# Head pairs across the array's halves in a dilated attention stage

**Profiler page.** How to read it: one execution, slowest core, us unless ns; L and a number is a source line. 1 busy time by engine, 2 the same in 40 slices (tenths; PEclk the granted TensorE clock), 3 DMA queues, 4 the chain that set the end, 5 groups by cost and what they waited for, 6 DMA issues and landing times.

```text
span 747.3 us, 16895 instructions; the slowest of 8 cores (739.9 to 747.3 us)
## 1 busy us (share of the span) xinstructions
PE 696.8 (93%) x5240; PEld 650.2 (87%) x5240; DVE 442.1 (59%) x1049; ACT 368.4 (49%) x804; POOL 178.0 (24%) x213
## 2 busy tenths in 40 slices
PE   0899999999989999999999999879999999999995
PEld 0799899998879999889898898679999999998995
DVE  5653344563553445655557457776867777679734
ACT  5433433333453265366556656754545545457532
POOL 0022222220001200000000002253534435358430
PEclk9999999999998999999999999988999999999999
DMA  8456995345782913514321401427030320202202
GB/s 238 131 190 212 273 329 190 134 149 158 245 251 84 299 65 135 152 32 143 93 81 37 155 22 57 137 103 295 26 114 22 135 109 28 114 23 86 87 1 80
DMA packets 38549, 97.44 MB, mean 130 GB/s; under 512 B 15464, under 2 KB 23936, under 8 KB 33200
## 3 DMA queue, kind: packets, MB, share of 16 engines
q1 hardware_dynamic: 38464, 96.37, 39.5%
HBM read 73.47 MB, written 23.28 MB: 129 GB/s over the span
## 4 chain that ended last, share of the span: by engine, by line
PE 74%; DVE 10%; DMA 5%; issue 4%; ACT 4%; POOL 3%; SPq 0%; DVEq 0%; ACTq 0%; POOLq 0%
PE z L1386 18%; PE z L1387 16%; PE z L1388 16%; DVE x_raw L1086 4%; PE g L1416 3%; DMA d_lo<-h_lo 3%; PE g L1446 3%; POOL h_lo L763 2%; PE sc L1473 2%; PE sc L1528 2%; PE o L1550 2%; PE g L1540 1%; PE sc L1457 1%; ACT h_hi L850 1%; DMA x_raw<-x 1%
## 5 line engine op out<-in xcount | busy, mean ns | idle before, releaser
L1386 PE MATMUL z<-h_hi,w_hi 128*128 128x256 f32 (+1 forms) x942 | 281.2, 299 | 14.1 <-POOL h_lo L763 7.2
L1387 PE MATMUL z<-h_lo,w_hi 128*128 128x256 f32 (+1 forms) x942 | 271.3, 288 | 0.0
L1388 PE MATMUL z<-h_hi,w_lo 128*128 128x256 f32 (+1 forms) x942 | 271.0, 288 | 0.0
L1386 PEld LDWEIGHTS z<-h_hi,w_hi 128*128 128x128 f32 x942 | 184.3, 196 | 23.7 <-issue 20.2
L1387 PEld LDWEIGHTS z<-h_lo,w_hi 128*128 128x128 f32 x942 | 184.6, 196 | 0.1
L1388 PEld LDWEIGHTS z<-h_hi,w_lo 128*128 128x128 f32 x942 | 184.1, 195 | 0.0
L1386 PE MATMUL z<-w_hi,h_hi 128*128 128x384 f32 (+1 forms) x272 | 95.0, 349 | 0.0
L1388 PE MATMUL z<-w_hi,h_lo 128*128 128x384 f32 (+1 forms) x272 | 91.7, 337 | 0.0
L1387 PE MATMUL z<-w_lo,h_hi 128*128 128x384 f32 (+1 forms) x272 | 91.6, 337 | 0.0
L774 POOL TENSOR_TENSOR l_i<-l_i,l_sq 128x256 f32<-128x256 f32 (+1 forms) x24 | 18.6, 794 | 188.5 <-DVE l_sq L1277 188.5
L763 POOL TENSOR_TENSOR h_lo<-x_raw,h_hi 128x1024 fp32r<-128x1024 f32 (+1 forms) x14 | 33.5, 2400 | 122.4 <-ACT h_hi L850 122.4
(11 more groups left out here) (275 smaller groups left out, 1214.4 us busy)
## 6 DMA issues: line engine op xcount, KB each, us to landing
h_hi<-d_hi SPq DMA_DIRECT2D x13, 1024.0 KB, 5.5
h_lo<-d_lo SPq DMA_DIRECT2D x13, 1024.0 KB, 8.2
w_big<-w SPq DMA_DIRECT2D x22, 512.0 KB, 5.0
x_raw<-x SPq DMA_DIRECT2D x15, 512.0 KB, 7.3
d_hi<-h_hi SPq DMA_DIRECT2D x7, 1024.0 KB, 8.0
d_lo<-h_lo SPq DMA_DIRECT2D x7, 1024.0 KB, 11.2
wo_raw<-wo SPq DMA_DIRECT2D x9, 512.0 KB, 4.1
d_v<-v_st SPq DMA_DIRECT2D x16, 192.0 KB
```

Source lines behind the costliest of these rows:

```text
L1386: mm(dst, a_hi, b_hi, start=start, stop=False)
L1387: mm(dst, a_hi, b_lo, start=False, stop=False)
L1388: return mm(dst, a_lo, b_hi, start=False, stop=stop)
```

**Timings so far.**

| | us |
|---|---|
| median of three runs | 749.67 (749.29 to 750.81) |
| the profiled execution | 748.83 |
| span of its slowest core, core 2 | 747.3 |
| spans of all cores | 739.9 to 747.3 |
| TensorE matmul busy (93% of the span) | 696.8 |
| VectorE busy (59%) | 442.1 |
| ScalarE busy (49%) | 368.4 |
| GpSimd busy (24%) | 178.0 |

**Task.**

```python
# A: six heads of width 64; every head evaluates three strided branches
DILATED = ((128, 1), (512, 4), (2048, 16))
scores = einsum('brnqhd,brnkhd->brnhqk', qb, kband) * (dh ** -0.5)
mx = max(where(valid, scores, -inf)); p = exp(scores - mx); l = sum(p)
o = einsum('brnhqk,brnkhd->brnqhd', p, vband) / l;  lse = mx + log(l)
o_a = sum(softmax(lse over branches) * o) * silu(g_A)
# B: causal convolution, gated linear recurrence.  C: HGRN2 with a matrix state per head
y = x + concat[o_a, o_b, o_c] @ W_out
```

**Change tried.** Two heads share a 128-row tile of queries and keys (64 rows each). The change handles them together, in 6 pairs with two parts each. The score matmuls of the two heads alternate, each with its own 64 rows and its own PSUM bank. VectorE scales the weights by the reciprocal of their sum before they are turned. For the values, the 64 value columns of each head stand in the array, writing to one half of the output's partitions each, and 128 turned weight columns stream. The result comes out already turned, so `a_o`, its turning and its gating step go; the gate multiplies the result directly.

```diff
-    for b in range(NBLK):
-        b0 = p2 + 5 * (b // 2) + 5 + 3 * (b % 2)
-        post[b0] += [("a4", b)] + ([("a1", b + 1)] if b + 1 < NBLK else [])
-        post[b0 + 1] += [("a6", b)] + ([("ax", b + 1)] if b + 1 < NBLK else [])
-    post[b0 + 2] += [("a8", 0)]
-    post[b0 + 4] += [("a8", 1)]
+    for n in range(NPR):
+        b0 = p2 + 6 + 5 * n
+        for at, step in enumerate((("a1", n, 0), ("a1", n, 1), ("ax", n), ("ar", n)), b0 - 4):
+            post[at] += [step]
+        for part in range(2):
+            post[b0 + 2 * part] += [("a4", n, part)]
+            post[b0 + 2 * part + 1] += [("a6", n, part)]
...
 # VectorE
-                STT(out=a_s[:], in0=SC[:, 0:SW], scalar=SCALE, in1=a_mask[:, b % QT, :], op0=ALU.mult, op1=ALU.add).then_inc(S["a_ev"], 1)
+                for x in range(2):
+                    STT(out=a_s[x][:, cols], in0=SC[:, x * 512:x * 512 + w], scalar=SCALE, in1=a_mask[:, n % QT, cols], op0=ALU.mult,
+                        op1=ALU.add).then_inc(S["a_ev"], 1)
...
+            elif k == "ar":
+                for x in range(2):
+                    b = 2 * s[1] + x
+                    dve.wait_ge(S["a_p"], b + 1)
+                    link(V.reciprocal(a_rl[:, b:b + 1], a_l[:, b:b + 1]))
+                    TS(a_s[x][:], a_s[x][:], a_rl[:, b:b + 1], None, ALU.mult).then_inc(S["a_pn"], 1)
...
-                TS(a_o[qt][:, h * HD:(h + 1) * HD], O[:, 0:HD], a_rl[:, b:b + 1], None, ALU.mult).then_inc(S["a_o"], 1)
+                TT(dst, O[:, 0:P].rearrange("p (r i) -> p r i", i=QI), dst, ALU.mult).then_inc(S["a_mix"], 1)
...
 # TensorE, scores
-                for k0 in range(0, NEAR, 512):
-                    k1 = min(k0 + 512, NEAR)
-                    mm(SC[:, k0:k1], q, knear[rows, c, k0:k1], start=True, stop=True)
-                for x in range(4):
-                    r = (qt * 4 + x) * 2
-                    ins = mm(SC[x * 32:(x + 1) * 32, NEAR:SW], q[:, x * 32:(x + 1) * 32],
-                             kfar[rows, c, r:r + 2, :].rearrange("p r i -> p (r i)"), start=True, stop=True)
+                halves = (slice(0, HD), slice(HD, P))
+                for x, rows in enumerate(halves):
+                    ins = mm(SC[:, x * 512:x * 512 + k1 - k0], qT[rows, c, qt * P:(qt + 1) * P], knear[rows, c, k0:k1], start=True, stop=True)
+                if part:
+                    for y in range(4):
+                        r = (qt * 4 + y) * 2
+                        for x, rows in enumerate(halves):
+                            ins = mm(SC[y * 32:(y + 1) * 32, x * 512 + k1 - k0:x * 512 + SW - k0], qT[rows, c, qt * P + y * 32:qt * P + (y + 1) * 32],
+                                     kfar[rows, c, r:r + 2, :].rearrange("p r i -> p (r i)"), start=True, stop=True)
...
 # TensorE, values
-                for j in range(NEAR // P):
-                    mm(O[:, 0:HD], a_pt[:, j, :], a_vn[:, j, :], start=j == 0, stop=False)
-                for x in range(4):
-                    rows = slice(x * 32, (x + 1) * 32)
-                    for a in range(2):
-                        ins = mm(O[rows, 0:HD], a_pt[:FC, 6 + a, rows], a_vf[:, (qt * 4 + x) * 2 + a, :], start=False, stop=a == 1)
+                for j in range(4 * part, min(4 * part + 4, NEAR // P)):
+                    for x, rows in enumerate(halves):
+                        ins = mm(O[rows, 0:P], a_vn[:, j, rows], a_pt[x][:, j % 4, :], start=j == 0, stop=False, skip_group_check=True)
+                if part:
+                    for y in range(4):
+                        cols = slice(y * 32, (y + 1) * 32)
+                        for a in range(2):
+                            for x, rows in enumerate(halves):
+                                ins = mm(O[rows, cols], a_vf[:, (qt * 4 + y) * 2 + a, rows], a_pt[x][:FC, 2 + a, cols], start=False, stop=a == 1,
+                                         skip_group_check=True)
```

More of the change, by code:

```diff
@@ L49 @@
 NBLK = NH * QT
+NPR = NCH * QT
+NFAR = 512
 SFAR = WIN - DILATED[1][0]
@@ L248, in plan @@
         post[pO + 11 + r] += [("s5", r)]
-    post[p2 + 2] += [("a1", 0)]
-    post[p2 + 3] += [("ax", 0)]
-    for b in range(NBLK):
-        b0 = p2 + 5 * (b // 2) + 5 + 3 * (b % 2)
-        post[b0] += [("a4", b)] + ([("a1", b + 1)] if b + 1 < NBLK else [])
-        post[b0 + 1] += [("a6", b)] + ([("ax", b + 1)] if b + 1 < NBLK else [])
-    post[b0 + 2] += [("a8", 0)]
-    post[b0 + 4] += [("a8", 1)]
+    for n in range(NPR):
[5 more added lines that the diff above has]
+            post[b0 + 2 * part + 1] += [("a6", n, part)]
     assert b0 + 4 < p3
@@ L347, in build @@
     small = sb("small_sb", [P, NCH, 8])
-    v_st, v_new = [sb(f"v_st{r}", [P, AW]) for r in range(2)], sb("v_new", [NT, AW])
+    v_st, v_new_at = [sb(f"v_st{r}", [P, AW]) for r in range(2)], end
+    v_new = sb("v_new", [NT, AW])
     shared = end
@@ L362, in build @@
     for k, (name, bufs) in enumerate((("l_xc", l_xc), ("l_r", l_r), ("l_i", l_i), ("l_sq", l_sq))):
-        bufs.append(nc.alloc_sbuf_tensor_at(f"{name}3", [P, NO], F32, offset=x_at + (16 * AW if k < 2 else 3 * 4 * KD * XW) + 4 * NO * (k % 2)))
-    a_vf, a_vn, a_mask = sb("a_vf", [FC, CLS, HD]), sb("a_vn", [P, NEAR // P, HD]), sb("a_mask", [P, QT, SW])
-    a_s, a_pt, a_o = sb("a_s", [P, SW]), sb("a_pt", [P, 8, P]), [sb(f"a_o{q}", [P, AW]) for q in range(QT)]
+        at = (v_new_at, x_at + 16 * AW + 4 * NO, x_at + 3 * 4 * KD * XW, x_at + 3 * 4 * KD * XW + 4 * NO)[k]
+        bufs.append(nc.alloc_sbuf_tensor_at(f"{name}3", [P, NO], F32, offset=at))
+    a_vf, a_mask = sb("a_vf", [FC, CLS, P]), sb("a_mask", [P, QT, SW])
+    a_s, a_pt = [sb("a_s0", [P, SW])], [sb(f"a_pt{x}", [P, 4, P]) for x in range(2)]
+    a_vn = nc.alloc_sbuf_tensor_at("a_vn", [P, NEAR // P, P], F32, offset=x_at)
+    a_s.append(nc.alloc_sbuf_tensor_at("a_s1", [P, SW], F32, offset=x_at + 4 * NEAR))
     a_stat = sb("a_stat", [P, 3 * NBLK])
@@ L451, in build @@
         elif s[0] == "a4":
-            use(s + (0,), "a_t0", s[1] + 1)
-            use(s + (1,), "a_t1", s[1] + 1)
+            use(s + (0,), "a_t0", 2 * s[1] + s[2] + 1)
+            use(s + (1,), "a_t1", 2 * s[1] + s[2] + 1)
         elif s[0] == "s3":
@@ L463, in build @@
     for s in steps:
-        if s[0] in ("a6", "a8", "ho") or s == ("s5", 0):
-            o_use[s], o_nth[s] = len(o_read), len(o_nth) + 1
-            o_read.append((S[{"a6": "a_o", "a8": "a_mix", "s5": "s_mix", "ho": "h_out"}[s[0]]], s[1] + 1))
+        if s[0] == "ho" or s == ("s5", 0) or s[0] == "a6" and s[2] == 0:
+            o_use[s] = len(o_read)
+            if s[0] != "a6":
+                o_nth[s] = len(o_nth) + 1
+            o_read.append((S[{"a6": "a_mix", "s5": "s_mix", "ho": "h_out"}[s[0]]], s[1] + 1))
         elif s[0] == "f6" and ev[s[1]]["g"] == NG:
@@ L486, in region_free @@
     def region_free(eng):
-        eng.wait_ge(S["a_mix"], QT)
+        eng.wait_ge(S["a_mix"], NPR)
         eng.wait_ge(S["ko_store"], 16 * NCH)
@@ L539, in load_w @@
                 if i == NW - 1:
-                    sp.wait_ge(S["a_scored"], NBLK)
+                    sp.wait_ge(S["a_scored"], 2 * NPR)
                 elif i >= NWA + 2:
@@ L570, in load_h, with load_v @@
             dma(flat(h_lo[r]), d_lo[g]).then_inc(S[f"h_in{r}"], 16)
-        def load_v(h):
-            c = slice(h * HD, (h + 1) * HD)
-            if h == 0:
+        def load_v(c):
+            if c == 0:
                 for r in range(2):
                     sp.wait_ge(S[f"v_store{r}"], v_stored(r, NV))
+                sp.wait_ge(S["h_lo"], len(xs))
             else:
-                sp.wait_ge(S["o_done"], o_nth[("a6", 2 * h - 1)])
+                sp.wait_ge(S["a_used"], 2 * QT * c)
+            c = slice(c * P, (c + 1) * P)
             dma(a_vf[:], d_v[0:FAR, c].rearrange("(i r) d -> i r d", r=CLS)).then_inc(S["av_in"], 16)
@@ L692, in _ @@
                     load_v(0)
-            elif k == "a6" and s[1] % 2 == 1 and s[1] + 1 < NBLK:
-                load_v(s[1] // 2 + 1)
+            elif k == "a6" and s[2] and s[1] % QT == QT - 1 and s[1] + 1 < NPR:
+                load_v(s[1] // QT + 1)
             elif k == "vi":
-                sp.wait_ge(S["h_lo"], len(xs))
+                sp.wait_ge(S["a_used"], 2 * NPR)
                 for r in range(2):
@@ L978, in _ @@
             elif k == "ax":
-                b = s[1]
-                act.wait_ge(S["a_max"], b + 1)
-                A(a_s[:], a_s[:], ACT.Exp, bias=a_nm[:, b:b + 1], accum_out=a_l[:, b:b + 1]).then_inc(S["a_p"], 1)
+                for x in range(2):
+                    b = 2 * s[1] + x
+                    act.wait_ge(S["a_max"], b + 1)
+                    A(a_s[x][:], a_s[x][:], ACT.Exp, bias=a_nm[:, b:b + 1], accum_out=a_l[:, b:b + 1]).then_inc(S["a_p"], 1)
             elif k == "a4":
-                b = s[1]
+                n = 2 * s[1] + s[2]
                 act.wait_ge(S["g_done"], g_use[s + (0,)] + 1)
-                if b:
-                    act.wait_ge(S["o_done"], o_nth[("a6", b - 1)])
```

(92 more changed lines are left out.)

**After the run.** Run time went up by 1.8%.

The changed kernel takes 763.94 us (763.19 to 764.38), the kernel before 750.24 us on the same occasion: a ratio of 1.0185 with a 95% interval of 1.0168 to 1.0202. It is slower by some 14 us. The profiled execution's slowest core, core 3, spans 762.0 us. The experiments ran on a later occasion, on which the kernel before took 748.75 us; each ratio is against the kernel before on its own occasion, and a difference in us from the changed kernel's 763.94 carries the 1.5 us between the two occasions. One execution in seven of the kernel before (770.85 us) and one in four of the kernel with useless matmuls (794.45 us) ran with a lower clock on one die, and the ratios leave them out.

A forecast was written before the change was run, and what follows sets the result against it. The prediction took TensorE alone to set the pace where the change acts. Its terms, 6 + 7 - 3 + 1 = 11 us saved, gave 738.5 us, range 732 to 746, with 0.86 for faster by over 0.2%.

The forecast's parts named there:

- TensorE alone sets the pace there, and what it saves reaches the end: Attention's stretch: TensorE busy without a gap, waits almost wholly on matmuls; five attention lines hold 26.3% of 190 us.
- Near scores save 6 us, as a pair overlaps only in the middle: Near score matmuls, 16.3 us: two heads in different row halves take three turns for four, saving 4 to 8 us.
- Near values save 7 us: Near value matmuls, 14.1 us: standing block 64 wide instead of 128, halves overlap, so about half, 7 us, saved.
- Far values cost 3 us: Far value matmuls: standing block goes from 32 to 64 wide, 4.2 us may grow to 8.4; 3 us lost taken.
- The last turning and its wait save 1 us: The attention's last turning and its wait, on the chain, go: about 1 us saved; turnings of weights stay.
- VectorE is under 60% busy, goes to about 65% and stays off the path: VectorE: twelve scalings of 928 columns add 13 us less the small ones removed; about 65% busy, off the path.
- The strongest way to the other side, 754 us: Halves don't overlap, scores and near values save nothing, far values lose 4 us, VectorE delays turnings; slower overall given 0.08.

**Why the prediction was wrong.**

The prediction was 738.5 us (732 to 746), faster; measured was 763.94 us, slower by 1.85%. **The main cause: the scaling of the weights, put ahead of their turning, stood in VectorE's in-order list behind the convolution of the next projection step. TensorE stood still ahead of the turnings for 18.7 us, in six waits of 2.0 to 3.9 us, and matmuls at the lower clock followed.** In five of the six, 16.8 us, the scaling came last; in the sixth ScalarE's reading of a PSUM bank ended 0.1 us behind the scaling. With the scaling alone moved one step earlier in the list the same kernel took 740.49 us, on an occasion on which the kernel before took 748.75.

The account of the pass over the branches B and C, from its start to the first step of the last phase, on each kernel's slowest core. Columns: stretch, its length, busy time of TensorE, weight loads, VectorE, ScalarE, GpSimd, then granted clock, DMA share, GB/s. First the kernel before:

```profile
265.00:494.00 229.00, 223.52 (x1666) 197.55 (x1665) 135.41 (x316) 135.66 (x285) 26.54 (x31) 0.99 0.29 94
```

the changed kernel:

```profile
266.00:508.50 242.50, 217.47 (x1656) 194.58 (x1654) 140.75 (x316) 135.47 (x285) 26.32 (x31) 0.94 0.26 87
```

and the one with the scaling a step earlier:

```profile
265.00:485.00 220.00, 206.91 (x1659) 184.05 (x1657) 141.64 (x316) 135.06 (x285) 26.55 (x31) 0.99 0.29 97
```

- **Matmul work.** At the same clock of 0.99, TensorE is busy 223.5 us before and 206.9 us with the scaling a step earlier: 16.6 us less.
- **Standing still.** 229.0 - 223.5 = 5.5 us before, 242.5 - 217.5 = 25.0 us after: 19.5 us more.
- **The clock.** For the same matmuls TensorE is busy 217.5 us in the changed kernel and 206.9 us with the scaling earlier: 10.6 us at a granted clock of 0.94 against 0.99.

The sum is -16.6 + 19.5 + 10.6 = +13.5 us, which is the pass's growth from 229.0 to 242.5 us. Ahead of the pass and behind it the spans of these cores differ by 1.2 us.

Point by point:

- *TensorE alone sets the pace there, and what it saves reaches the end*: right for the kernel before, but it held only as long as nobody else came last. With the scaling a step earlier, 9.0 us of the 16.6 reach the end of the pass; 13.1 us of standing still remain there against 5.5.
- *Near scores save 6 us, as a pair overlaps only in the middle*: too careful. Their busy time went from 20.6 to 11.0 us, 9.6 us less; the far scores, for which nothing had been put down, halved too, from 5.7 to 3.0. The Trainium skill, "TensorEngine Tiling (Array Packing)", section "Theoretical Speedup", gives up to a factor of two where a dimension is 64 or less; the trace agrees, at 20.6 / 11.0 = 1.9.
- *Near values save 7 us*: 17.5 to 10.5 us, as forecast.
- *Far values cost 3 us*: the sign was right, 5.4 to 6.5 us, a cost of 1.1. An instruction went from 28 to 34 ns (6.5 us over 192); the doubling that was feared for a standing block twice as wide did not come.
- *The last turning and its wait save 1 us*: 1.0 us of matmuls and 0.7 us of waiting went.
- *VectorE is under 60% busy, goes to about 65% and stays off the path*: the step that failed. Its share of the pass stayed at 58% (140.75 of 242.5 us), and it was on the path all the same. A share says how much an engine does, not when it comes to one instruction. The scaling was a new link on the way from exponential to turning. VectorE had the time of one projection step for it, 24 matmuls at 0.12 to 0.17 us, so 2.9 to 4.1 us, and in that time it first had a convolution of 2.1 us and other work to do. With the scaling a step earlier VectorE's share was higher, 64% (141.64 of 220.0 us), and no wait for the scaling was left.
- *The clock* was in no term of the sum. In the kernel before it stood at 1.00 from 300 to 460 us, where TensorE was busy 158.8 of 160 us. In the changed kernel it was 0.50 in the 2.8 us behind the wait of 3.91 us. The Trainium skill, "TensorE: Matmul & The Clock Gate", section "HAM oscillation — how this bites in real kernels", describes a matmul loop that starts slow again after each wait for a DMA; the trace agrees for waits on another engine, at 0.21 us between starts behind each of the six waits against 0.12 us later. With useless matmuls in place of the waits the clock of the dies came back from 0.964 to 0.985, and the kernel took 755.56 us (1.0089 of the kernel before, against 1.0185), though TensorE did 21.6 us more.
- *The strongest way to the other side, 754 us*: its main part, halves that don't overlap, did not come about. Its last clause, turnings held up "by a microsecond or so", named the right place; the hold-up was 3.5 to 3.9 us at four pairs and 2.0 at two, and the clock came on top.

Not settled: what part of the 13.1 us of standing still that remain with the scaling a step earlier belongs to the pairs. The trace puts 4.3 us down to ScalarE's reading of the bank ahead of the turnings, 3.6 us to two small copies by VectorE late in the pass (2.5 in the kernel before), and 2.1 us to VectorE's copy of the weights at the first pair, where VectorE had waited 5.9 us for the exponential; nothing was run on these.

**What to carry to other kernels.**

When a change puts a new operation between two engines, find the instructions that stand ahead of it in its engine's list and add up the chain against the time the waiting engine has until it gets there; a busy share under 60% says nothing on that. Waits of 2 to 4 us on TensorE can cost more than their length, where matmuls behind them run at the lower clock: 19.5 us more standing still cost another 10.6 us here. The cure was to move one operation one step in the list, with no work saved: from 1.0185 to 0.9897 of the time before.

**What the runs showed of the hardware.**

Two matmuls of 64 rows in the two row halves, each to its own PSUM bank, overlap almost wholly although each float32 matmul is issued as two instructions: four instructions of 512 columns for two heads take 6.8 us over six pairs, where two per head took 13.5 us over twelve. Useless matmuls in place of a wait made the kernel faster, 1.0089 against 1.0185 of the kernel before. The clock's answer to short waits was not even. In the changed kernel, from 280 to 480 us, the stretches of 20 us that hold one of the six waits of 2.0 to 3.9 us show a granted clock of 0.83 to 0.92, and those without one show 1.00. With the scaling a step earlier, a wait of 2.14 us at 291.7 us stands in a stretch with 0.91, while the waits of 0.3 to 1.84 us at the other five pairs, and one of 2.45 us at 467.0 us, stand in stretches with 1.00.
